# Two places for rounded output-projection weights in freed memory, a slot loaded during the attention, and changed seams in the expert stages

## The chip, the cores and the metric

The kernel runs on one core of one Trainium2 chip. The time is the device time of one execution in microseconds (us); lower is better. Everything is fp32 in and out; large projections use rounded fp32 parts.

## The reference

One sequence of 256 tokens, 1024 wide, passes a first block and then a second block of two layers. The first block (a mixer of pooling and attention, a gated feed-forward of width 2816 with a short convolution, an embedding gate) is not touched here. A layer of the second block, cut to what matters:

```python
proj = x @ w_in                      # layer 0: sparse attention; layer 1: latent attention
mix = attention(proj)                # 12 heads of 64
xa = cross_attention(proj, mem)      # 4 heads over 256 memory rows
y = concat([mix, xa]) @ w_out        # 1024 x 1024
x = layer_norm(ALPHA * x + y)
f = hier_moe(x)
x = layer_norm(ALPHA * x + f)

def hier_moe(x):                     # 4 groups of 4 experts, top 1 group, top 2 experts
    gate = ...                       # [token, 16], two entries per token not zero
    h = silu(x @ w_gate[e]) * (x @ w_up[e]) * gate[:, e]     # 1024 -> 512, for each e
    return sum_e h @ w_down[e]                               # 512 -> 1024
```

The weights of the 16 experts are 96 MiB (100.7 MB) a layer, and the kernel reads all of them.

## The kernel before, in words

**Rounded projections.** A projection with weights w is computed from a rounded high part `phi` (ScalarE's cast, L2445) and a rounded rest `plo` (VectorE's subtraction w - phi, L1674, "cut"). The weights come in pieces of 128 x 1024, numbered through the kernel. A piece lies at one of four places, place p % 4, and each place holds phi and plo of one piece. TensorE runs three kinds of products on it (phi, phi with the rest of x, plo; L989). ScalarE's cast of piece p waits (semaphore `s_pc`) until TensorE has used the piece that lay at the same place, p - 4. The order of each engine is written out by hand: the casts in ScalarE's program, the cuts in VectorE's, so each stands in line with evacuations, rotations and exponentials. The pieces that matter: n3 (118 to 121) and n5 (122), the last of layer 0's input projection; `oa` (123 to 130), layer 0's output projection; `m0` and on (131 to 138), layer 1's input projection; `ob` (139 to 146), layer 1's output projection. The first pieces of `oa` and `ob` are cast and cut before the attention, the rest after it. In layer 1 the first two come ahead of the projections of the latent attention (`project(n)`, with `turned_heads` behind them), the third and fourth between them.

**Expert weights.** Each expert matrix is loaded as two halves of 1 MiB, so a layer has 16 experts x 3 matrices x 2 = 96 halves. They go to 22 homes of 128 x 2048, 19 of which are used again in a cycle and 3 once (`ONCE`). Homes lie in the weight slots (slot0 to slot4, two homes each), in `arena` (the attention's work memory, homes in columns 0 to 10240), in the ring of the expert stage and in small buffers. `FIRST[i][n]` is the home of half n in layer i for n < 22. SyncE issues the 22 first loads in the order of the homes (`expert_loads`, from L830), with a wait in front of some: homes 1 to 4 for slots or early stages, 5 and 8 for counts of `s_pv` (the attention's products, from when the arena is free), 12 for slot 2, 14 for the end of the whole output projection (homes 14 to 17 are slot3 and slot4, where the rounded pieces lie: places 0 and 1 in slot3's memory, 2 and 3 in slot4's), 20 and 21 for the normed rows and the logits. Then it issues the reloads, half 22 to 95, each behind a wait on `wf`, TensorE's count of consumed halves; a reload waits for the half that used its home last.

**The expert stage for few tokens.** If no expert has more than 64 tokens, which is the case here, each expert works on 64 slots, and two experts p stand side by side in one pass; 8 passes of a gate projection and an up projection (`project`, L1425, 128 x 64 by 512 columns, fp32) and a down projection (`down`, L1454). In the order of TensorE's program, pass p is: gate(p), down(p-1), a small matmul for slots, up(p), in passes 1, 3 and 5 the `gather` of the next two pairs' rows, `scatter(p-1)`, then transposes of the middle product (L1500). The gather turns rows by one-hots (L1397) into banks that the down projection's result occupied, so it waits for ScalarE (`y0`, L2713) and VectorE (`y1`, L2263) to have copied it out, and its half 0 stands ahead of the scatter, half 1 behind it. The scatter (L1467) multiplies the rounded parts of the down result with rounded one-hots into four banks that add up the layer's sum. In the last pass ALPHA * x is added by `residual` (L1404) with an identity: its part 0 between the halves of up(7), its part 1 before down(7) and inside the scatter. The last down projection is split by columns, 2 x 512, and its scatter (L1473) and the statistics of the layer norm (L2200) follow half by half. VectorE makes the residual's part 1 (L2295) and then the last middle product (L2299).

Lines that the steps of the prediction touch and that the functions below don't hold: evacuations of projections L1656 and L1658 (VectorE), L2421 (ScalarE); masked scores L2047; exponentials L2661; first matmuls of the sparse attention L1097; projections of layer 1 L1602, turned heads L1618; expert logits L1347; gathered rows L2249 and copies of slots L2235; turned hidden rows L2736.

Of the kernel before, what the change touches and what calls it, by code (L numbers as in the profile page):

```python
# [86 lines left out]
FIRST = ([0, 1, 2, 3, 4, 5, 6, 19, *range(7, 19), 20, 21], [0, 5, 6, 1, 2, 3, 4, 19, *range(7, 19), 20, 21])  # L87
# [76 lines left out]
def build(nc, ins, out, const, onehot, scratch):  # L164
    ctx = ExitStack()
    with ctx:
# [14 lines left out]
        s_hi = sem("s_hi")  # L181
# [52 lines left out]
        with ExitStack() as same:  # L234
            arena_r = same.enter_context(nc.sbuf_tensor("arena_r", [128, 4096], F32R))
# [253 lines left out]

        def used(p, c):  # L490

            return s_pc, 2 * p + 1 + c
# [245 lines left out]
        def sync_program(e):  # L738
# [83 lines left out]

            def same_count(i, path):
# [6 lines left out]
            def expert_loads(i, held, after):  # L830

                s = s_m[i]
                for n in range(NHALF):
# [12 lines left out]
                    if n == 5:  # L846
                        e.wait_ge(s_pv, (40, 72)[i])
                    elif n == 8:
# [3 lines left out]
                    elif n == 14:  # L852
                        e.wait_ge(s_pc, 2 * units[name_of[held[2]]]["pieces"][1])
# [12 lines left out]
                for n in range(NHALF, 96):  # L866
                    e.wait_ge(s["wf"], half_done(half_before(i, n)))
                    expert_half(i, n)
                if after:
# [6 lines left out]
                    e.wait_ge(s["wf"], half_done(95))  # L876
# [16 lines left out]
            for i in range(2):  # L893
# [3 lines left out]
                for n, h, old in many_loads[i][NHALF:]:  # L897
# [7 lines left out]
                    expert_half(i, n, h)  # L905
# [9 lines left out]
        def tensor_program(e):  # L915
# [76 lines left out]
            def cut(p):  # L992
                e.wait_ge(s_cut, p + 1)
                return [a[:, 0:piece[p][2]] for a in pieces[p % 4]]
# [385 lines left out]
            def few_tokens(i, s):  # L1380
                def gather(m, hf):
# [4 lines left out]
                    elif hf == 0:  # L1386
                        e.wait_ge(s["pl"], m)
                        e.wait_ge(s["y0"], 2 * (2 * m - 1))
                        e.wait_ge(s["y1"], 2 * (2 * m - 1))
                    else:  # L1390
                        e.wait_ge(s["xa"], 2 * m + 1)
                        e.wait_ge(s["xb"], 2 * m + 1)
                    for b in range(2):
                        for c in range(2):
# [45 lines left out]
                def down(p):  # L1440
# [3 lines left out]
                    for part in range(2):  # L1444
                        for ee in range(2):
                            e.wait_ge(*half_loaded(i, half_number("d", p, ee, part)))
                        if p < 7:
                            blocks = [(f, hf) for f in (2 * part, 2 * part + 1) for hf in range(2)]
                        else:
                            blocks = [(f, part) for f in range(4)]  # L1450
                        for f, hf in blocks:
                            for ee in range(2):
                                o = f * 128 + ee * 64
                                ins_ = e.matmul(psum[2 + hf][64 * ee:64 * ee + 64, :], turned[:, o:o + 64],  # L1454
                                                down_view(i, p, ee, f, hf), start=(f == 0), stop=(f == 3))
                        ins_.then_inc(s["wf"])

                def scatter(p):
                    e.wait_ge(s["bb"], p + 1)
                    for hf in range(2):  # L1460
                        if p == 7 and hf:
                            residual(1, 1)
                        e.wait_ge(s["y0"], 2 * p + hf + 1)
                        e.wait_ge(s["y1"], 2 * p + hf + 1)
                        if p < 7:
                            for t in range(2):
                                ins_ = e.matmul(psum[4 + 2 * t + hf][:, :], hots[:, p % 2, t * 128:t * 128 + 128],  # L1467
                                                y_parts[t][:, hf * 512:hf * 512 + 512], start=(p == 0), stop=False)
                            ins_.then_inc(s["sc"])
                            continue  # L1470
                        for t in range(2):
                            for part in range(2):
                                ins_ = e.matmul(psum[4 + 2 * t + hf][:, :], hots[:, p % 2, t * 128:t * 128 + 128],  # L1473
                                                y_parts[part][:, hf * 512:hf * 512 + 512], start=False,
                                                stop=(part == 1))
# [5 lines left out]
                for p in range(8):  # L1481
# [20 lines left out]
                e.wait_ge(s["rl"], 2)  # L1502
                residual(1, 0)
                down(7)
                scatter(7)

            def many_tokens(i, s):
# [12 lines left out]
                def down(ex):  # L1520
                    for hf in range(2):
                        e.wait_ge(*half_loaded(i, half_number("d", ex // 2, ex % 2, hf), True))
                    hd = yes[ex % 2]
# [122 lines left out]
        def vector_program(e):  # L1646
# [22 lines left out]
            def cut(p0, p1):  # L1669
                for p in range(p0, p1):  # L1670
                    u, j, m = piece[p]
                    phi, plo = pieces[p % 4]
# [523 lines left out]
            def finish_summed(i, s):  # L2196
# [8 lines left out]
                e.wait_ge(s["sc"], 16)  # L2205
# [24 lines left out]
            def few_tokens(i, s):  # L2230
# [22 lines left out]
                def keep_down(p):  # L2253

                    e.wait_ge(s["gv"], 2 * p + 2)
                    for hf in range(2):
                        part = slice(hf * 512, hf * 512 + 512)
                        e.wait_ge(s["y0"], 2 * p + hf + 1)
# [10 lines left out]
                        e.scalar_tensor_tensor(y_parts[1][:, part], psum[2 + hf][:, :], slot_gate[:, p:p + 1],  # L2269
# [15 lines left out]
                for p in range(8):  # L2285
                    if p:
# [4 lines left out]
                        keep_down(p - 1)  # L2291
                    if p == 7:
# [741 lines left out]
```

## Time and profile before

| what | value |
|---|---|
| time, median of 3 runs | 1046.08 us (1045.98 to 1046.68) |
| profiled execution, its own time | 1041.19 us |
| its span | 1039.4 us |
| mean granted clock of TensorE | 0.996 |
| TensorE busy | 995.2 us, 96% |
| VectorE busy | 556.3 us, 54% |
| ScalarE busy | 403.8 us, 39% |
| GpSimd busy | 112.4 us, 11% |
| moved by DMA | 292.29 MB, mean 281 GB/s |

The rest of the page stands on one execution, the profiled one. The span is from its first to its last instruction; the execution's own time holds what lies around it too. A busy share is a mean over stages that differ: two stages of the second block, the expert stages (about 507 to 708 us and 825 to 1026 us), take nearly all of those bytes, and the attention stages before them take little.

Expert stages by the trace: layer 0 from 507.29 us (first L1425) to the statistics at 707.73, layer 1 from 824.92 to 1025.78. The attention of layer 0 starts at 422.91, that of layer 1 at 758.39.

### The profile page before, as it was taken

What the parts mean: (1) busy time and instruction counts of PE and PEld (TensorE: products, weight loads), DVE (VectorE), ACT (ScalarE), POOL (GpSimd) and SP (SyncE); (2) the same over time, 40 slices, a digit from 0 to 9 for tenths busy, and PEclk for the clock granted to TensorE, in tenths of its full rate; (3) what the DMA queues carried; (4) which work ended last, traced back from release to release, by engine and by line L of the source; (5) the groups of instructions that cost most, each with busy time, mean ns of one, the idle gap of its engine ahead of it and who ended that gap; (6) DMA issues with size and microseconds to landing.
All of it is one profiled execution on the core that took longest, in us unless ns stands there. A gap on an engine that the chain in (4) does not pass through costs nothing.

```text
span 1039.4 us, 15398 instructions
## 1 busy us (share of the span) xinstructions
PE 995.2 (96%) x5856; PEld 670.3 (64%) x5856; DVE 556.3 (54%) x1199; ACT 403.8 (39%) x791; POOL 112.4 (11%) x149
## 2 busy tenths in 40 slices
PE   7999999999999999899999999999999999999994
PEld 7978899999876888778634333337667733333331
DVE  5756656666447744765333333457665413434374
ACT  5565456656336455773212112123483312121220
POOL 0722101111001000250002000000131002000000
PEclk9999999999999999999999999999999999999998
DMA  9872676555355535409999999995348999999992
GB/s 328 206 244 86 208 231 222 179 195 211 122 202 195 161 116 202 184 8 362 420 421 410 422 421 420 423 404 207 135 181 317 372 423 410 420 422 421 422 411 107
DMA packets 94189, 292.29 MB, mean 281 GB/s; under 512 B 11214, under 2 KB 44158, under 8 KB 70558
## 3 DMA queue, kind: packets, MB, share of 16 engines
q1 hardware_dynamic: 93422, 289.54, 72.8%
q0 software_dynamic: 688, 1.71, 0.5%
q8 instruction: 49, 0.80, 0.3%
q14 instruction: 30, 0.25, 0.1%
HBM read 289.98 MB, written 1.25 MB: 280 GB/s over the span
## 4 chain that ended last, share of the span: by engine, by line
PE 81%; DVE 11%; issue 3%; DMA 2%; ACT 2%; POOL 0%; SPq 0%; DVEq 0%; POOLq 0%; ACTq 0%
PE ps L989 36%; PE ps L1425 16%; PE ps L1454 10%; DVE yTr L2263 4%; PE ps L1142 3%; PE ps L1097 2%; PE ps L1120 2%; PE ps L1397 2%; PE ps L931 2%; DMA w<-in_moe_w_down 1%; DVE plo L1674 1%; PE ps L1500 1%; PE ps L1270 1%; PE ps L938 1%; PE ps L1347 1%
## 5 line engine op out<-in xcount | busy, mean ns | idle before, releaser
L1674 DVE TENSOR_TENSOR plo<-w,phi 128x1024 fp32r<-128x1024 f32 (+3 forms) x147 | 177.0, 1224 | 127.7 <-ACT phi L2445 127.6
L2445 ACT CAST phi<-w 128x1024 fp32r<-128x1024 f32 (+3 forms) x147 | 148.6, 1034 | 132.8 <-PE ps L989 122.5
L1425 PE MATMUL ps<-w,arena 128*64 128x512 f32 x472 | 135.7, 595 | 0.2 <-DMA w<-in_moe_w_up 0.2
L989 PE MATMUL ps<-hTr,phi 128*128 128x256 f32 x472 | 131.1, 278 | 0.3 <-DVE yTr L1816 0.3
L989 PE MATMUL ps<-hTr,plo 128*128 128x256 f32 x472 | 130.5, 276 | 0.0
L989 PE MATMUL ps<-yTr,phi 128*128 128x256 f32 x472 | 130.5, 276 | 0.0
L2235 DVE CAST hots<-ps 128x256 fp32r<-128x256 f32 x16 | 6.8, 423 | 182.1 <-PE ps L1435 172.1
L989 PE MATMUL ps<-phi,hTr 128*128 128x512 f32 (+2 forms) x240 | 94.1, 392 | 0.8 <-issue 0.7
L989 PE MATMUL ps<-phi,yTr 128*128 128x512 f32 (+2 forms) x240 | 93.2, 388 | 0.0
L1425 PE MATMUL ps<-arena 128*64 128x512 f32 x280 | 89.3, 595 | 0.8 <-issue 0.7
L989 PEld LDWEIGHTS ps<-hTr,phi 128*128 128x128 f32 x472 | 88.6, 188 | 0.7 <-issue 0.4
L989 PEld LDWEIGHTS ps<-hTr,plo 128*128 128x128 f32 x472 | 88.7, 188 | 0.0
L989 PEld LDWEIGHTS ps<-yTr,phi 128*128 128x128 f32 x472 | 88.6, 188 | 0.0
L2263 DVE SCALAR_TENSOR_TENSOR yTr<-ps,small,yTr 32x512 fp32r<-32x512 f32 x112 | 83.7, 748 | 2.1
L1454 PE MATMUL ps<-w,ring 128*64 128x512 f32 x328 | 81.8, 593 | 0.8 <-ACT ring L2736 0.4
L1425 PEld LDWEIGHTS ps<-w,arena 128*64 128x64 f32 x472 | 41.3, 137 | 61.5 <-issue 60.2
L2713 ACT ACTIVATE yTr<-ps,small 128x512 fp32r<-128x512 f32 x60 | 36.7, 688 | 98.5 <-PE ps L1454 89.6
L2834 POOL TENSOR_TENSOR small<-small 128x1 f32<-128x1 f32 (+1 forms) x18 | 11.7, 650 | 460.7 <-DVE small L1716 355.8
L1454 PEld LDWEIGHTS ps<-w,ring 128*64 128x64 f32 x328 | 26.9, 137 | 45.7 <-issue 44.4
L989 PE MATMUL ps<-plo,hTr 128*128 128x512 f32 (+2 forms) x144 | 55.0, 382 | 0.0
L1425 PE MATMUL ps<-ring,arena 128*64 128x512 f32 x120 | 54.3, 595 | 0.0
L989 PEld LDWEIGHTS ps<-phi,hTr 128*128 128x128 f32 x240 | 45.1, 188 | 11.0 <-issue 2.7
(361 smaller groups left out, 1713.3 us busy)
## 6 DMA issues: line engine op xcount, KB each, us to landing
w<-in_moe_w_down SPq DMA_DIRECT2D x41, 1024.0 KB, 14.7
w<-in_moe_w_up SPq DMA_DIRECT2D x31, 1024.0 KB, 16.9
w<-in_moe_w_gate SPq DMA_DIRECT2D x28, 1024.0 KB, 15.1
w<-in_w_up SPq DMA_DIRECT2D x22, 1024.0 KB, 7.7
arena<-in_moe_w_gate SPq DMA_DIRECT2D x18, 1024.0 KB, 13.0
arena<-in_moe_w_up SPq DMA_DIRECT2D x17, 1024.0 KB, 11.5
arena<-in_moe_w_down SPq DMA_DIRECT2D x15, 1024.0 KB, 21.8
w<-in_w_out SPq DMA_DIRECT2D x6, 2048.0 KB, 9.7
```

The costliest lines, as they stand in the source:

```text
L931: e.matmul(bank[:, 0:width], ident, mask if width == 256 else ident, start=True, stop=True)
L989: ins_ = e.matmul(o, l[a], r[b], start=first and i == 0, stop=last and i == 2, skip_group_check=group)
L1097: ins_ = e.matmul(psum[2 * (u % 2) + j["half"]][:, q * 256:q * 256 + w], lq, kk, start=True, stop=True)
L1120: ins_ = e.transpose(bk[:, o * 128:o * 128 + 128], prob(j["J"])[:, c:c + 128], ident)
L1142: ins_ = e.matmul(ob[hp:hp + 64, t * 128:t * 128 + 128], *m[o], start=(o == 0), stop=(o == len(m) - 1))
L1397: ins_ = e.transpose(gathered(m, hf, b)[:, o:o + 128], x_block(t, 4 * hf + 2 * b + c), one_hots[:, t, :, t, :].bitcast(F32))
L1425: ins_ = e.matmul(bank[64 * ee:64 * ee + 64, :], xg[:, k, o:o + 64], half_view(i, kind, p, ee, ab)[:, c, :], start=(k == 0), stop=(k == 7))
L1454: ins_ = e.matmul(psum[2 + hf][64 * ee:64 * ee + 64, :], turned[:, o:o + 64], down_view(i, p, ee, f, hf), start=(f == 0), stop=(f == 3))
L1674: e.tensor_tensor(plo[:, 0:m], slots[u % 3][:, j * m:j * m + m], phi[:, 0:m].bitcast(F32), ALU.subtract).then_inc(s_cut)
L2263: ins_ = e.scalar_tensor_tensor(y_parts[t][other, part], psum[2 + hf][own_, :], slot_gate[own_, p:p + 1], y_parts[t][own_, part].bitcast(F ...
L2445: e.copy(pieces[p % 4][0][:, 0:m], slots[u % 3][:, j * m:j * m + m]).then_inc(s_cast)
L2713: ins_ = e.mul(y_parts[part][:, hf * 512:hf * 512 + 512], psum[2 + hf][:, :], slot_gate[:, p:p + 1])
```

## The change

Five edits.

1. Pieces of the two output projections `oa` and `ob` use four other places in turn: 0, 1 and two new ones, 4 and 5, in columns 6144 to 10240 of the arena (`place_of`; the rounded view `arena_r` is lengthened for them). `piece_at` finds the piece that lay at a place before, and casts wait for that one. Slot 4, homes 16 and 17, is then free once the last pieces before `oa` or `ob` at places 2 and 3 are used. `FIRST` gives halves to homes in another order, `FREED` is the order in which SyncE issues the first 22 loads, with homes 16 and 17 early; the four homes that hold rounded pieces (`PLACES`) each wait for one of the last four pieces of the output projection. In layer 1 homes 5 and 6 no longer wait for the attention.
2. In layer 1 the cast and the cut of `ob`'s third and fourth piece move from between the projections to after the attention. In layer 0 the first two casts of `oa` wait for other n3 pieces than before, by the new places.
3. In passes 1, 3 and 5 the order on TensorE becomes scatter half 0, gather half 0, scatter half 1, gather half 1, and the gather waits for the parts of the down result one bank at a time.
4. The last down projection of each layer has three parts of 512, 256 and 256 columns, the third in another bank. Its last two halves of weights (94 and 95) are each loaded as two halves of their columns, in runs of 1 KB. `residual(1, 0)` and `residual(1, 1)` stand between its first two parts; the scatter of the whole follows behind the third.
5. For p = 7 VectorE makes the middle product first and the residual's part 1 after it.

```diff
-FIRST = ([0, 1, 2, 3, 4, 5, 6, 19, *range(7, 19), 20, 21], [0, 5, 6, 1, 2, 3, 4, 19, *range(7, 19), 20, 21])
+TWICE = 94
+FIRST = ([0, 1, 2, 3, 4, 16, 17, 19, 5, *range(8, 16), 6, 7, 18, 20, 21],
+         [0, 5, 6, 1, 2, 3, 4, 19, 16, 17, 7, *range(10, 16), 8, 9, 18, 20, 21])
+FREED = ([*range(5), 16, 17, 5, *range(8, 16), 6, 7, *range(18, 22)],
+         [0, 16, 17, *range(1, 8), *range(10, 16), 8, 9, *range(18, 22)])
+PLACES = ((14, 15, 6, 7), (14, 15, 8, 9))
...
+        for a in (6144, 8192):
+            pieces.append([arena_r[:, b:b + 1024] for b in (a, a + 1024)])
+        heads = [first_piece(name) for name in ("oa0", "ob0")]
+        def place_of(p):
+            for p0 in heads:
+                if p0 <= p < p0 + 8:
+                    return (0, 1, 4, 5)[(p - p0) % 4]
+            return p % 4
+        def piece_at(at, p):
+            return max((q for q in range(p) if place_of(q) == at), default=None)
...
+        WHOLE = [(0, slice(0, 512), psum[2]), (1, slice(0, 512), psum[3])]
+        LAST = [WHOLE[0], (1, slice(0, 256), psum[3][:, 0:256]), (1, slice(256, 512), psum[1][:, 0:256])]
...
+            def last_halves(i, homes):
+                for piece in range(2):
+                    at = slice(256 * piece, 256 * piece + 256)
+                    for n, h in zip(range(TWICE, 96), homes):
+                        e.dma_start(halves[i][h].rearrange("p (c n) -> p c n", n=512)[:, :, at],
+                                    half_source(i, n)[:, :, at]).then_inc(s_tail if piece else s_wh[h], 16)
...
-                for n in range(NHALF):
+                for n in FREED[i]:
...
-                    if n == 5:
+                    if n == (5, 7)[i]:
                         e.wait_ge(s_pv, (40, 72)[i])
-                    elif n == 8:
+                    elif n == (8, 10)[i]:
                         e.wait_ge(s_pv, (48, 80)[i])
                     elif n == 12:
                         e.wait_ge(*consumed(held[2]))
-                    elif n == 14:
-                        e.wait_ge(s_pc, 2 * units[name_of[held[2]]]["pieces"][1])
+                    elif n in (16, 17):
+                        e.wait_ge(s_pc, 2 * piece_at(n - 14, heads[i]) + 2)
+                    elif n in PLACES[i]:
+                        e.wait_ge(s_pc, 2 * (heads[i] + 4 + PLACES[i].index(n)) + 2)
...
-                for n in range(NHALF, 96):
+                for n in range(NHALF, TWICE):
                     e.wait_ge(s["wf"], half_done(half_before(i, n)))
                     expert_half(i, n)
+                e.wait_ge(s["wf"], max(half_done(half_before(i, n)) for n in range(TWICE, 96)))
+                last_halves(i, [home(i, n) for n in range(TWICE, 96)])
...
                     for b in range(2):
+                        if m and hf == 0:
+                            e.wait_ge(s["y0"], 2 * (2 * m - 1) - 1 + b)
+                            e.wait_ge(s["y1"], 2 * (2 * m - 1) - 1 + b)
+                        elif m:
+                            e.wait_ge(s["xb" if b else "xa"], 2 * m + 1)
...
-                    for part in range(2):
+                    for part in range(2 if p < 7 else 3):
+                        if part == 1 and p == 7:
+                            e.wait_ge(s["rl"], 2)
+                            residual(1, 0)
+                            residual(1, 1)
...
+                        if part == 2:
+                            e.wait_ge(s_tail, 32 * (i + 1))
...
+                def last_scatter():
+                    e.wait_ge(s["bb"], 8)
+                    for n, (hf, at, _) in enumerate(LAST):
+                        e.wait_ge(s["y0"], 15 + n)
+                        e.wait_ge(s["y1"], 15 + n)
                         for t in range(2):
                             for part in range(2):
+                                ins_ = e.matmul(psum[4 + 2 * t + hf][:, at], hots[:, 1, t * 128:t * 128 + 128],
+                                                y_parts[part][:, hf * 512:hf * 512 + 512][:, at], start=False,
+                                                stop=(part == 1 and n != 1))
                         ins_.then_inc(s["sc"])
...
                     if p in (1, 3, 5):
-                        gather(p // 2 + 1, 0)
-                    if p:
+                        for hf in range(2):
+                            scatter(p - 1, (hf,))
+                            gather(p // 2 + 1, hf)
+                    elif p:
                         scatter(p - 1)
-                    if p in (1, 3, 5):
-                        gather(p // 2 + 1, 1)
...
-                e.wait_ge(s["rl"], 2)
-                residual(1, 0)
                 down(7)
-                scatter(7)
+                last_scatter()
...
-                e.wait_ge(s["sc"], 16)
+                e.wait_ge(s["sc"], 17)
...
+                    e.wait_ge(s["sl"], p + 1)
+                    e.wait_ge(s["wf"], block_done("u", p))
+                    e.tensor_tensor(middle, middle, psum[1][:, :], ALU.mult).then_inc(s["hm"])
                     if p == 7:
...
-                    e.wait_ge(s["sl"], p + 1)
-                    e.wait_ge(s["wf"], block_done("u", p))
-                    e.tensor_tensor(middle, middle, psum[1][:, :], ALU.mult).then_inc(s["hm"])
...
             for n in range(6):
                 project(n)
-                if n == 1:
-                    cut(p0 + 2, p0 + 4)
...
-            mixed("ob", 1, first_piece("ob0"), 4)
+            mixed("ob", 1, first_piece("ob0"), 2)
...
-                    if p >= 4:
-                        e.wait_ge(s_pc, 2 * (p - 4) + 2)
-                    e.copy(pieces[p % 4][0][:, 0:m], slots[u % 3][:, j * m:j * m + m]).then_inc(s_cast)
+                    old = piece_at(place_of(p), p)
+                    if old is not None:
+                        e.wait_ge(s_pc, 2 * old + 2)
+                    e.copy(pieces[place_of(p)][0][:, 0:m], slots[u % 3][:, j * m:j * m + m]).then_inc(s_cast)
...
-                if n == 1:
-                    cast(p0 + 2, p0 + 4)
...
-            cast(p0 + 4, p0 + 8)
+            cast(p0 + 2, p0 + 8)
```

VectorE's and ScalarE's copies of the last down result (L2263, L2713) follow its three parts in the same way, and the path for many tokens, which does not run on these inputs, is adapted.

## Rows read from the trace of the kernel before

**Rows 1.** The page: megabytes per microsecond in 40 slices; the chain by engine.
```profile
GB/s 328 206 244 86 208 231 222 179 195 211 122 202 195 161 116 202 184 8 362 420 421 410 422 421 420 423 404 207 135 181 317 372 423 410 420 422 421 422 411 107
...
PE 81%; DVE 11%; issue 3%; DMA 2%; ACT 2%; POOL 0%; SPq 0%; DVEq 0%; POOLq 0%; ACTq 0%
```

**Rows 2.** Waits of TensorE: total us, times, longest; entries at three lines.
```profile
PE ps L1397 <- DVE yTr L2263: 6.7, 6, 1.1
...
PE ps L1618 <- DVE arena L1658: 1.5, 2, 1.1
...
PE ps L1602 <- DVE hT L1656: 0.3, 1, 0.3
```

**Rows 3.** Timeline, end of layer 1: start, us, engine, work, count, [idle before, releaser].
```profile
1008.56 3.65 PE L1425 MATMUL ps<-w,arena 128*64 128x512 f32 x16 [0.19 <-DMA w<-in_moe_w_up]
...
1010.73 2.36 DVE L2295 SCALAR_TENSOR_TENSOR arena_r<-x,arena_r 128x1024 fp32r<-128x1024 f32 x2
...
1013.86 0.66 PE L1500 MATMUL ps<-cst,ring 128*128 128x128 f32 x4 [0.52 <-DVE ring L2299]
...
1019.25 3.65 PE L1454 MATMUL ps<-w,ring 128*64 128x512 f32 x16 [0.41 <-DMA w<-in_moe_w_down]
...
1024.57 1.18 PE L1473 MATMUL ps<-yTr,hots 128*128 128x512 f32 x4
...
1025.78 0.70 DVE L2200 BATCH_NORM_STATS2 small<-ps 128x6 f32<-128x512 f32 x1 [0.16 <-PE ps L1473]
```

**Rows 4.** Timeline, seam before layer 0's attention.
```profile
411.13 2.01 ACT L2445 CAST phi<-w 128x1024 fp32r<-128x1024 f32 x2 [4.10 <-DMA w<-in_w_out]
...
414.78 0.69 DVE L1656 COPY arena<-ps 128x512 f32<-128x512 f32 x1 [0.21 <-PE ps L989]
...
418.24 0.35 ACT L2661 ACTIVATE arena<-arena 128x180 f32<-128x180 f32 x1 [2.94 <-DVE arena L2047]
...
420.21 0.39 ACT L2421 ACTIVATE arena<-ps 128x256 f32<-128x256 f32 x1 [0.60 <-PE ps L989]
...
422.91 1.58 PE L1097 MATMUL ps<-arena 64*128 64x128 f32 x16 [1.43 <-ACT arena L2421]
```

**Rows 5.** Timeline, VectorE between the projections of layer 1.
```profile
742.89 2.36 DVE L1674 TENSOR_TENSOR plo<-w,phi 128x1024 fp32r<-128x1024 f32 x2 [0.86 <-ACT phi L2445]
```

**Rows 6.** Timeline, layer 0's gather in pass 1.
```profile
539.42 6.10 DVE L2263 SCALAR_TENSOR_TENSOR yTr<-ps,small,yTr 32x512 fp32r<-32x512 f32 x8
...
545.66 1.21 PE L1397 MATMUL ps<-one_hots,x 128*128 128x128 f32 x8 [1.10 <-DVE yTr L2263]
```

**Rows 7.** Timeline, SyncE's queue, waits and issues before layer 1's expert stage.
```profile
801.25 8.97 SPq L821 DMA_DIRECT2D w<-in_moe_w_down  x3
...
810.26 1.60 SPq L821 DMA_DIRECT2D w<-in_moe_w_up  x3
...
828.62 0.33 SPq L821 DMA_DIRECT2D spare<-in_moe_w_gate  x1
```

**Rows 8.** Windows: length; busy of PE, PEld, DVE, ACT, POOL; clock, DMA share, GB/s.
```profile
808.00:812.00 4.00, 4.00 (x27) 3.63 (x26) 2.00 (x5) 1.56 (x3) 0.09 (x1) 1.00 0.42 129
...
840.00:850.00 10.00, 9.67 (x48) 4.13 (x49) 0.55 (x5) 1.18 (x2) 0.00 (x0) 1.00 1.02 423
...
1012.00:1014.00 2.00, 1.49 (x7) 0.82 (x6) 1.77 (x2) 0.00 (x0) 0.00 (x0) 1.00 1.06 390
...
705.00:706.00 1.00, 1.00 (x5) 0.82 (x5) 0.38 (x1) 0.83 (x2) 0.00 (x0) 1.00 1.10 356
```

**Rows 9.** Timeline, end of layer 0.
```profile
689.39 1.20 PE L1404 MATMUL ps<-arena_r,turn_gate 128*128 128x512 f32 x4
...
696.28 0.66 PE L1500 MATMUL ps<-cst,ring 128*128 128x128 f32 x4 [0.96 <-DVE ring L2299]
```

**Rows 10.** The page: issues of one load, count, KB each, us to landing.
```profile
w<-in_w_up SPq DMA_DIRECT2D x22, 1024.0 KB, 7.7
```

**Rows 11.** Timeline, TensorE before layer 0's expert stage.
```profile
494.30 3.74 PE L1347 MATMUL ps<-wge,ring 128*128 128x128 f32 x32
```

More of the change, by code:

```diff
@@ L234, in build @@
         with ExitStack() as same:
-            arena_r = same.enter_context(nc.sbuf_tensor("arena_r", [128, 4096], F32R))
+            arena_r = same.enter_context(nc.sbuf_tensor("arena_r", [128, 10240], F32R))
         arena = sb("arena", [128, ARENA])
@@ L904, in sync_program @@
                         e.wait_ge(s["uf"], 8 * p + 8)
-                    expert_half(i, n, h)
+                    if n < TWICE:
+                        expert_half(i, n, h)
+                last_halves(i, [many_loads[i][n - 96][1] for n in range(TWICE, 96)])
                 if after:
@@ L993, in cut @@
                 e.wait_ge(s_cut, p + 1)
-                return [a[:, 0:piece[p][2]] for a in pieces[p % 4]]
+                return [a[:, 0:piece[p][2]] for a in pieces[place_of(p)]]
             def tok3_steps(bks, pair, n, p0, steps, each=2, rows=None, ready=None):
@@ L1447, in down @@
                         if p < 7:
-                            blocks = [(f, hf) for f in (2 * part, 2 * part + 1) for hf in range(2)]
+                            blocks = [(f, *WHOLE[hf]) for f in (2 * part, 2 * part + 1) for hf in range(2)]
                         else:
-                            blocks = [(f, part) for f in range(4)]
-                        for f, hf in blocks:
+                            blocks = [(f, *LAST[part]) for f in range(4)]
+                        for f, hf, at, bank in blocks:
@@ L1452, in down @@
                             for ee in range(2):
                                 o = f * 128 + ee * 64
-                                ins_ = e.matmul(psum[2 + hf][64 * ee:64 * ee + 64, :], turned[:, o:o + 64],
-                                                down_view(i, p, ee, f, hf), start=(f == 0), stop=(f == 3))
+                                ins_ = e.matmul(bank[64 * ee:64 * ee + 64, :], turned[:, o:o + 64],
+                                                down_view(i, p, ee, f, hf)[:, at], start=(f == 0), stop=(f == 3))
@@ L1456, in down, with scatter @@
                         ins_.then_inc(s["wf"])
-                def scatter(p):
+                def scatter(p, halves_=(0, 1)):
                     e.wait_ge(s["bb"], p + 1)
-                    for hf in range(2):
-                        if p == 7 and hf:
-                            residual(1, 1)
+                    for hf in halves_:
                         e.wait_ge(s["y0"], 2 * p + hf + 1)
                         e.wait_ge(s["y1"], 2 * p + hf + 1)
[L1465 to L1470, printed above, removed]
+                        for t in range(2):
+                            ins_ = e.matmul(psum[4 + 2 * t + hf][:, :], hots[:, p % 2, t * 128:t * 128 + 128],
+                                            y_parts[t][:, hf * 512:hf * 512 + 512], start=(p == 0), stop=False)
+                        ins_.then_inc(s["sc"])
@@ L1671, in cut @@
                     u, j, m = piece[p]
-                    phi, plo = pieces[p % 4]
+                    phi, plo = pieces[place_of(p)]
                     e.wait_ge(s_cast, p + 1)
@@ L2255, in keep_down @@
                     e.wait_ge(s["gv"], 2 * p + 2)
-                    for hf in range(2):
-                        part = slice(hf * 512, hf * 512 + 512)
-                        e.wait_ge(s["y0"], 2 * p + hf + 1)
+                    for n, (hf, at, bank) in enumerate(LAST if p == 7 else WHOLE):
+                        part = slice(hf * 512 + at.start, hf * 512 + at.stop)
+                        e.wait_ge(s["y0"], 2 * p + n + 1)
                         if p < 7:
@@ L2268, in keep_down @@
                             continue
[L2269 removed]
+                        e.scalar_tensor_tensor(y_parts[1][:, part], bank[:, :], slot_gate[:, p:p + 1],
                                                y_parts[0][:, part].bitcast(F32), ALU.mult,
@@ L2707, in keep_down @@
                     e.wait_ge(s["gv"], 2 * p + 2)
-                    for hf in range(2):
-                        e.wait_ge(s["wf"], block_done("d", p) - (p == 7 and hf == 0))
+                    for n, (hf, at, bank) in enumerate(LAST if p == 7 else WHOLE):
+                        e.wait_ge(s["wf"], 47 + n if p == 7 else block_done("d", p))
                         if p:
@@ L2712, in keep_down @@
                         for part in range(2 if p < 7 else 1):
-                            ins_ = e.mul(y_parts[part][:, hf * 512:hf * 512 + 512], psum[2 + hf][:, :], slot_gate[:, p:p + 1])
+                            ins_ = e.mul(y_parts[part][:, hf * 512 + at.start:hf * 512 + at.stop], bank[:, :],
+                                         slot_gate[:, p:p + 1])
                         ins_.then_inc(s["y0"])
```

16 lines of the change are left out of this document (5 added, 11 removed).

## The prediction, made before the changed kernel ran

> **What bounds the kernel now.** I read the page's slices first, then its chain, then TensorE's waits, and only then single stretches. The reader is to see two things at once in the slices and the chain [rows 1]. TensorE holds 81% of the chain. And in the two expert stages (slices 19 to 27 and 32 to 38) the transfers run at about 420 GB/s without a break. So there are two candidates for the bound there, and the waits say how near they are to each other. TensorE's list holds only small entries; those that this change touches are 6.7 us before the later gathers (L1397, six times) and 1.5 and 0.3 us before a turn of heads and a projection of layer 1 (L1618, L1602) [rows 2]. At the end of layer 1 TensorE waits 0.19 and then 0.41 us for weights [rows 3]. That is the important pair: TensorE consumes an expert half faster than the stream brings it, lives on the 22 halves loaded ahead, and has used up its lead exactly at the end. Whatever makes TensorE faster inside an expert stage is worth only what the stream gains too.
>
> **Seam before layer 0's attention (lost time).** The first two rounded pieces of oa take places 0 and 1. By the old numbering they stood in places 3 and 0, whose last users were the second and third piece of n3; now they wait for the third and the fourth, the last. ScalarE made both casts from 411.13 to 413.14, when their weights had landed [rows 4]. The last n3 piece is used up only when VectorE can evacuate it, at 414.78 [rows 4]. So the second cast starts at 414.8 and ends at 415.8 (half of 2.01 us for two), 2.7 us later. VectorE's cut of it (1.2 us, half of the 2.36 of two [rows 5]) ends at 417.0, and its evacuation, which stood at 414.78, slips to about 417.05, by 2.3 us. Behind it are queued the rotations, the masked scores of the compressed keys and, on ScalarE, the exponentials at 418.24, which waited 2.94 us for VectorE [rows 4]: no slack, so they slip by 2.3 too. ScalarE's evacuations behind them, which end the wait before the attention's first matmul at 422.91 (it had idled 1.43 us on ScalarE [rows 4]), had some 0.6 us of slack, as the last of them had itself idled 0.60 us on TensorE [rows 4]. I take a loss of 1.6 us. Bounds: 0, if the chain there has more room than I see, and 2.7, the whole delay of the cast.
>
> **Seam before layer 1's attention (gained time).** The cast and cut of ob's third and fourth piece leave the projections. On VectorE the cut stood there for 2.36 us, after 0.86 us of waiting for the cast [rows 5], ahead of an evacuation and the rotations for which TensorE then waits 1.1 us (the longer of the two L1618 waits) and 0.3 us [rows 2]. Both waits go: 1.4 us. Bounds 0.3 and 2.4 (the whole cut). The two casts and cuts reappear after the attention, where layer 0 already makes six in this order beside out-projection matmuls; I price them at 0. If that cover were gone, the third piece would be late by a cut, 1.2 us.
>
> **Gathers.** In passes 1, 3 and 5 TensorE is done at 544.56 and idles 1.10 us until VectorE's eight pieces of the down result end at 545.52, then does eight transposes (1.21 us) [rows 6] and four scatters (1.18 us for four such matmuls [rows 3]). Half of both no longer needs VectorE's second half and moves in front of it: 0.6 + 0.6 = 1.2 us a time, 3.6 a layer, if nothing else binds. VectorE is next late, with its share of the gathered columns. The bounds are 0 and 1.9 us a time.
>
> **The stream.** Slot 4 (homes 16 and 17) is loaded during the attention, when the queue is empty, in layer 1 also homes 5 and 6; two homes of the attention's memory come late instead. After the out-projection's last cut the queue still has ten halves to bring, as before. What changes there is one wait: home 14 was issued when the whole out-projection was over (the third of three issues that end at 810.22 [rows 7]), and the transfers were busy only 0.42 of 808 to 812 [rows 8], 2.3 us lost. Now 14, 15 and the two late homes follow piece by piece and the gap closes. But the first reload is issued at 828.62, when TensorE has used the first two halves [rows 7], and that time stays. Before, eight halves from 809.8 took 8 x 2.48 us (1.05 MB at 423 GB/s [rows 8]), to 829.6 after the same starting delay: the reload stood 1.0 to 1.1 us in the queue. That is all the stream can gain; the rest of the closed gap opens again as idle time ahead of 828.62. I take 1.1 us a layer, bounds 0 and 2.3. So of the 3.6 us from the gathers 2.5 turn into waits for weights, from the last down but one on.
>
> **The last pass.** Layer 1: the second half of the last up-projection starts with its weights, 1.1 us earlier than 1008.56. The middle product no longer stands behind VectorE's 2.36 us of residual at 1010.73; the transposes' 0.52 us wait goes [rows 3], 0.5 us (in layer 0 it is 0.96 [rows 9], 0.9). The residual's last matmuls lose their cover: two ran while the hidden rows were copied, two while VectorE finished. Now all four stand between two parts of the down-projection: 1.20 us a group [rows 9], 1.0 with the overlap of its neighbours, bounds 0 and 1.2. The 0.41 us wait at 1019.25 goes, since TensorE comes 0.6 us earlier to weights that come 1.1 us earlier and it needs only half of their columns. The narrow matmuls do the same columns: 3.65 us for both parts. From the start of the second half to the last statistics it is 6.53 us now (1019.25 to 1025.78 [rows 3]). After: 3.5 us of matmuls, then the first scatter, whose result VectorE sees 1.2 us after its start (1024.57 to 1025.78), then two statistics of 0.7 each beside the narrow scatters: 6.0 to 6.1. So the split saves 0.5 us, not half the tail, because all scatters now queue behind the last part.
>
> The last two halves are cut into runs of 1 KB. In 2 KB runs the transfers make 390 GB/s, in 1 KB runs (m1) 356, against 423 in the long runs [rows 8]. For 2.1 MB that is 5.9 instead of 5.4 us: landing gains 0.6 instead of 1.1 us, about 1018.2, while TensorE reaches the last part near 1019.8. So it is hidden, by 1.6 us.
>
> **Sum.** Layer 0: +1.6, then -1.1 - 0.9 + 1.0 - 0.5 = -1.5. Layer 1: -1.4, then -1.1 - 0.5 - 0.4 + 1.0 - 0.5 = -1.5. Together -2.8; I take -2.9, as layer 0's stream stood a little ahead. The profiled execution took 1041.19 us, 1.8 more than its span, and so would take 1038.3. The median of the three runs is 1046.08, 4.9 us above it; with the same difference the forecast is **1043.2 us**.
>
> **Rivals.**
> The stream doesn't bind. If the transfers gain as much as TensorE, the 2.5 us a layer are kept: -7.9, 1038.2. For it: only 0.6 us of waiting is seen before. Against: those waits lie exactly where a lead would run out, and the stream is at its rate all along.
> The stream gains nothing, so that the change does not do what its memory is freed for. If the reloads start no earlier, the two 1.1 go: -0.7, 1045.4. For it: the first reload hangs on TensorE alone. Against: it stood in the queue by my sum.
> The narrow matmuls don't halve, the case on the other side. If a pair of 256 columns took as long as one of 512, the last parts would cost 3.65 us more a layer: 7.3 - 2.9 = +4.4, 1050.5. It turns the sign once a pair takes 0.7 of the wide one. Against it: 32 fp32 matmuls of 128 columns take 3.74 us [rows 11], 0.12 each, in proportion.
> Short transfers pay their start one after another. Two transfers of 1 MB in 1 KB runs, issued together, land after 7.7 us [rows 10], of which 5.9 is data: 1.8 us of start and end. If each of the four halved transfers paid it in a row, two starts more, the last would land at 1018.2 + 3.6 = 1021.8, 2 us behind TensorE, in each layer: +1.1, 1047.2. Against: transfers of 2.48 us each now follow each other with no such gap. The Trainium skill speaks for this rival: DMA: Bandwidth & Descriptors, section Bandwidth, advises to batch to 1 MiB and more for 75% of peak, and fits 2.0 us plus the bytes at 436 GB/s to one transfer. By that estimate four of 0.52 MB take 12.8 us against 8.8 for two of 1.05 MB. The trace does not agree for queued transfers: it shows 2.48 us for 1 MB.
>
> **How the numbers follow.** The forecast gets 0.54, with its own range 1041.5 to 1044.7 (the bounds of the seam and of the stream partly offset). Stream free 0.13, stream without gain 0.23, narrow matmuls 0.06, starts in a row 0.04. A difference under 0.2% (2.1 us) can't be told from no change here. Faster than 1044.0: 0.46 of the forecast's share and 0.13, rounded to 0.60; slower than 1048.2: 0.07; within: 0.33. The range 1037.9 to 1047.0 takes in the first two rivals with their prices and leaves out the last two, 0.10, with the far ends of the bounds.
>
> **What would show it.** Right: ScalarE's exponentials near 420.5 and the attention of layer 0 at 424.5; no wait of TensorE at L1618 in layer 1's projections; transfers busy through the end of the out-projection and idle shortly before the first reload; TensorE's waits before L1397 down to some tenths and new waits for weights of 2 to 3 us in the last down-projections and the last up-projection of each layer; last statistics 6 us after the second part of the last down-projection starts. Wrong: the expert stage of a layer shorter by over 3 us or not shorter at all, L1454 pairs of 256 columns well over 0.22 us apart, or the attention of layer 0 starting at 422.9 as before.

## The result, and the profile after

The changed kernel takes 1066.48 us (median of 4 runs, 1063.94 to 1070.51) against 1046.03 us (4 runs): ratio 1.0195, 95% interval 1.0172 to 1.0219. It is slower by 20 us, and the forecast said faster by 3. Executions of one kernel come in two lengths some 5 us apart, which lie in the first block, the same code in both kernels (SyncE issues the load of w_ple, a late weight of that block, at 285.21 us in the profile of before and at 290.35 in that of after), so that like against like the loss is 22.6 us for the short ones and 23 to 24 for the long ones. So stages are compared by their lengths inside each trace.

| stage, from the traces | before | after |
|---|---|---|
| w_ple issue to the first matmul of layer 0's attention | 137.70 | 139.19 |
| layer 0: that attention, to the first out-projection matmul | 44.31 | 45.32 |
| layer 0: out-projection, to the first expert matmul | 40.07 | 40.10 |
| layer 0: expert stage, to the end of the first statistics | 201.17 | 199.83 |
| to the first matmul of layer 1's attention | 49.93 | 48.62 |
| layer 1: attention | 26.60 | 26.58 |
| layer 1: out-projection | 39.93 | 47.52 |
| layer 1: expert stage | 201.60 | 217.91 |

The last two lines hold the loss, 7.6 and 16.3 us; the others sum to -0.1. The page of after shows where to look: the slices' transfer rates, and the chain by engine.

```profile
GB/s 333 194 230 118 210 226 187 164 218 171 146 169 236 144 79 294 160 41 389 384 421 410 421 421 422 422 356 75 1 10 419 420 423 409 422 422 421 423 412 120
...
PE 78%; DMA 11%; DVE 6%; ACT 2%; issue 2%; SPq 1%; POOL 0%; DVEq 0%; POOLq 0%; ACTq 0%
```

Against [rows 1], slices 28 to 30 have fallen from 207, 135 and 181 GB/s to 75, 1 and 10, and DMA holds 11% of the chain instead of 2%. From 742 to 799 us, layer 1's attention included, next to nothing is transferred (1 GB/s), and from slice 31 to the last one the transfers run without a break. The timeline of after says why, in SyncE's loads and VectorE's cut of ob's third and fourth piece (start, time from the first one's start to the last one's end, work, count).

```profile
728.07 0.38 SPq L779 DMA_DIRECT2D w<-in_mla_w_uq  x1
734.96 0.34 SPq L779 DMA_DIRECT2D w<-in_mla_w_ukv  x1
796.82 2.36 DVE L1719 TENSOR_TENSOR arena_r<-w,arena_r 128x1024 fp32r<-128x1024 f32 x2 [0.41 <-ACT arena_r L2489]
799.21 0.37 SPq L779 DMA_DIRECT2D w<-in_w_out  x1
799.62 0.58 SPq L844 DMA_DIRECT2D spare<-in_moe_w_gate  x1
800.25 1.40 SPq L844 DMA_DIRECT2D w<-in_moe_w_gate  x3
```

SyncE's loads in the kernel before, which the prediction had not read for this stretch:

```profile
745.28 0.37 SPq L756 DMA_DIRECT2D w<-in_w_out  x1
745.69 0.58 SPq L821 DMA_DIRECT2D spare<-in_moe_w_gate  x1
751.74 0.34 SPq L821 DMA_DIRECT2D w<-in_moe_w_gate  x1
752.12 3.02 SPq L821 DMA_DIRECT2D w<-in_moe_w_up  x3
783.23 8.03 SPq L821 DMA_DIRECT2D arena<-in_moe_w_gate  x5
```

The load of w_out is that of ob1, the second half of the weights of layer 1's output projection. It goes into the slot of ob0, whose third and fourth piece the change now cuts only after the attention. The cut ends at 796.82 + 2.36 = 799.18, and the load is issued at 799.21. Counted from the load of w_ple, it comes 48.8 us later than before (508.86 against 460.07), and the 22 first expert loads stand behind it in SyncE's program. Of such a wait the Trainium skill says in DMA: Bandwidth & Descriptors, section Anatomy of one DMA — SWDGE (gpsimd) path, that "any semaphore wait happens on the issuing sequencer before dispatch". The trace agrees: SyncE issues nothing between 734.96 and 799.21, and 0.41 us after the load of w_out comes the first expert load.

What followed, in TensorE's waits from the out-projection on (total, times, longest) and in windows (length; busy of PE, PEld, DVE, ACT, POOL; clock, DMA share, GB/s), after:

```profile
PE ps L1462 <- DMA yT<-in_moe_w_up: 10.2, 1, 10.2
PE ps L1026 <- DVE plo L1719: 5.6, 1, 5.6
PE ps L1497 <- DMA w<-in_moe_w_down: 2.6, 2, 1.3
```

```profile
783.00:800.00 17.00, 16.80 (x122) 11.86 (x119) 9.60 (x27) 9.17 (x29) 5.20 (x5) 1.00 0.00 1
800.00:810.00 10.00, 4.43 (x19) 3.36 (x18) 1.93 (x2) 3.00 (x4) 0.00 (x0) 0.81 0.98 373
810.00:820.00 10.00, 10.00 (x39) 8.03 (x38) 7.68 (x12) 0.88 (x1) 0.91 (x1) 0.84 1.01 423
850.00:860.00 10.00, 1.80 (x6) 0.66 (x8) 0.00 (x0) 0.00 (x0) 0.00 (x0) 0.53 1.02 424
```

The out-projection waits 5.6 us for the cut of a piece whose weights came late, and the granted clock of these 20 us is 0.81 and 0.84. The other 2.0 of the 7.6 us go with that clock: in e4 below, TensorE waits 3.0 us at this place, the clock stays at 1.00, and the stage is 3.3 us longer. In the expert stage TensorE uses up what has come, waits 10.2 us for the first late half and 7.4 us more, in eight waits, for others. From then on the stream sets the pace: 2.1 MB of w_out and 100.7 MB of experts at about 415 GB/s are 248 us, from 799 to 1047; in the windows the rate falls from 350 GB/s before 1046 to 46 after 1048.

### The profile page after: what moved, and what is told of

Same layout as the page of the kernel before. It is cut to its first block, busy times and chain, and to the rows that moved or that the text cites. A ratio compares the mean times of both kernels' runs of the same rounds, so it can differ in the third digit from the quotient of the medians.

```text
span 1068.7 us, 15491 instructions
## 1 busy us (share of the span) xinstructions
PE 1008.4 (94%) x5896; PEld 683.6 (64%) x5896; DVE 555.8 (52%) x1201; ACT 404.0 (38%) x793; POOL 112.6 (11%) x149
## 4 chain that ended last, share of the span: by engine, by line
PE 78%; DMA 11%; DVE 6%; ACT 2%; issue 2%; SPq 1%; POOL 0%; DVEq 0%; POOLq 0%; ACTq 0%
PE ps L1026 34%; PE ps L1462 17%; PE ps L1497 8%; DMA w<-in_moe_w_up 5%; PE ps L1179 3%; DMA yT<-in_moe_w_up 3%; DMA spare<-in_moe_w_up 2%; PE ps L1134 2%; PE ps L1157 2%; PE ps L968 2%; PE ps L1434 1%; PE ps L1507 1%; SPq L844 1%; PE ps L1307 1%; PE ps L1644 1%
## 5 line engine op out<-in xcount | busy, mean ns | idle before, releaser
L1719 DVE TENSOR_TENSOR plo<-w,phi 128x1024 fp32r<-128x1024 f32 (+3 forms) x139 | 167.0, 1221 | 136.0 <-ACT phi L2489 135.9
L2489 ACT CAST phi<-w 128x1024 fp32r<-128x1024 f32 (+3 forms) x139 | 140.2, 1030 | 142.1 <-PE ps L1026 126.2
L1462 PE MATMUL ps<-w,arena 128*64 128x512 f32 x496 | 147.3, 598 | 13.0 <-DMA yT<-in_moe_w_up 10.2
L1462 PE MATMUL ps<-arena 128*64 128x512 f32 x256 | 100.6, 596 | 2.2 <-DMA hT<-in_moe_w_up 0.9
L1462 PEld LDWEIGHTS ps<-w,arena 128*64 128x64 f32 x496 | 45.6, 137 | 77.9 <-issue 76.9
L1026 PE MATMUL ps<-phi,yTr 128*128 128x512 f32 (+2 forms) x208 | 81.7, 393 | 5.6 <-DVE plo L1719 5.6
L1026 PE MATMUL ps<-phi,hTr 128*128 128x512 f32 (+2 forms) x208 | 81.9, 394 | 0.8 <-issue 0.7
L2757 ACT ACTIVATE yTr<-ps,small 128x512 fp32r<-128x512 f32 (+1 forms) x62 | 37.1, 674 | 104.2 <-PE ps L1497 91.2
L1497 PE MATMUL ps<-arena,ring 128*64 128x512 f32 (+1 forms) x176 | 57.4, 517 | 0.9 <-DMA ring<-in_moe_w_down 0.9
```

Source lines behind the costliest of these rows:

```text
L1026: ins_ = e.matmul(o, l[a], r[b], start=first and i == 0, stop=last and i == 2, skip_group_check=group)
L1462: ins_ = e.matmul(bank[64 * ee:64 * ee + 64, :], xg[:, k, o:o + 64], half_view(i, kind, p, ee, ab)[:, c, :], start=(k == 0), stop=(k == 7))
L1497: ins_ = e.matmul(bank[64 * ee:64 * ee + 64, :], turned[:, o:o + 64], down_view(i, p, ee, f, hf)[:, at], start=(f == 0), stop=(f == 3))
L1719: e.tensor_tensor(plo[:, 0:m], slots[u % 3][:, j * m:j * m + m], phi[:, 0:m].bitcast(F32), ALU.subtract).then_inc(s_cut)
L2489: e.copy(pieces[place_of(p)][0][:, 0:m], slots[u % 3][:, j * m:j * m + m]).then_inc(s_cast)
L2757: ins_ = e.mul(y_parts[part][:, hf * 512 + at.start:hf * 512 + at.stop], bank[:, :], slot_gate[:, p:p + 1])
```

## The experiments

The theory (A): the moved cut holds the load of ob1, and that holds SyncE's queue. Rival B: the new homes and the waits of homes 16 and 17, now first in the order, hold it. Rival C: the split tail and its short transfers cost the time. The kernel before, measured beside them, had a median of 1043.30 us for e1 to e4 and 1046.62 us for e5 to e8, and the expectations count from 1046.1; so the ratios and the stages decide, and not the medians.

**e1, the moved cut alone** on the kernel before:

```diff
-                if n == 1:
-                    cut(p0 + 2, p0 + 4)
...
-            mixed("ob", 1, first_piece("ob0"), 4)
+            mixed("ob", 1, first_piece("ob0"), 2)
...
-                if n == 1:
-                    cast(p0 + 2, p0 + 4)
...
-            cast(p0 + 4, p0 + 8)
+            cast(p0 + 2, p0 + 8)
```

> The kernel before with one edit alone: cast and cut of ob's third and fourth piece stand behind layer 1's attention; places, homes and everything else as before. Theory A (the load of ob's second slab waits for the cut of ob's fourth piece, and in SyncE's queue the expert loads of layer 1 wait behind it): all of the loss comes with it. The w_out load is issued near 794 us instead of 745, the out-projection waits 5 to 6 us for a cut, the expert stage of layer 1 gets 15 to 18 us longer; time 1064 to 1072 us. Rival B (the new homes and their waits in SyncE's order hold the queue): none of that is here, so within 2 us of 1046. Rival C (the tail in three parts, the loads in runs of 1 KB): within 2 us of 1046 as well.

Measured: 1066.13 us (2 runs), ratio 1.0221 (1.0186 to 1.0256). Out-projection 48.68 us, expert stage of layer 1 217.21. SyncE's timeline of e1, which has none of the new places:

```profile
793.74 0.37 SPq L756 DMA_DIRECT2D w<-in_w_out  x1
794.15 0.58 SPq L821 DMA_DIRECT2D spare<-in_moe_w_gate  x1
```

One edit, without a new home and without the split tail, brings the whole loss. B and C fall as causes of it.

**e2, layer 1 as before** (places, homes, order and cut of layer 1 restored in the changed kernel):

```diff
-        heads = [first_piece(name) for name in ("oa0", "ob0")]
+        heads = [first_piece(name) for name in ("oa0",)]
...
+                if n == 1:
+                    cut(p0 + 2, p0 + 4)
```

> The changed kernel with layer 1's places, homes, order of loads and cut as they were before; layer 0's new places and the edits of the expert stages stay in both layers. Theory A: the loss is gone. Layer 0 is as in the changed kernel (2.5 us lost before its expert stage, 1.3 won in it), layer 1's expert stage wins 1.5, its seam nothing: 1045.8 us, between 1044 and 1047.5. Rival B: gone here too, as layer 1's order is the old one. Rival C: most of the loss stays, 1055 or more.

Measured: 1043.09 us, ratio 0.9997 (0.9977 to 1.0018). The loss is gone. Layer 1's expert stage, with the edits 3 to 5 alone, takes 200.94 us, 0.66 less than before where 1.5 was expected. Of the 2.5 us expected ahead of layer 0's expert stage 1.5 are there, as the clock did not fall in its attention (last section).

**e3, the load of ob1 moved back in the queue:**

```diff
-            for name in ("uq", "ukv", "ob1"):
+            for name in ("uq", "ukv"):
...
+                    if i == 1 and n == 12:
+                        load("ob1")
```

> The changed kernel with one load moved in SyncE's queue: ob's second slab is issued behind the eleven expert loads that wait for nothing after the attention, and in front of the one for slot 2. Theory A: SyncE issues homes 0, 16, 17, 1 to 6 between 735 and 760 us and the stream is back, so the expert stage of layer 1 takes 199 to 200 us instead of 217; the slab itself is still issued only when the fourth piece is cut, so the out-projection's wait of 5 to 6 us for a cut and its low clock stay (7.6 us in all). Sum 1046.1 - 0.1 + 7.6 - 1.5 = 1052 us, between 1049 and 1055. Rival B: homes 16 and 17 still stand first and hold the rest, nothing changes, 1064 or more. Rival C: as B.

Measured: 1048.65 us, ratio 1.0050 (1.0024 to 1.0077). The expert stage is back at 199.52 us with homes 16 and 17 still ahead of the slots, so B is out here too. The out-projection stays long, 50.20 us, 10.3 more than before where 7.6 were expected: TensorE waits 7.6 us there, as from the issue of the load to the cast of its first piece 9.8 us pass instead of 7.8 in after.

```profile
PE ps L1028 <- DVE plo L1721: 7.6, 1, 7.6
```

So the loss is two separate ones with one cause: the stream's (e3 against after, 18.4 us of expert stage) and the out-projection's own.

**e4, the load of ob1 in two halves.** The first half of ob0's slot is free once its two early pieces are cut:

```diff
+            def load_half(h):
+                e.wait_ge(s_cut, first_piece("ob0") + 2 + 2 * h)
...
+            load_half(0)
...
+                    if i == 1 and n == 12:
+                        load_half(1)
```

> The changed kernel with the load of ob's second slab made in two halves: the first into the half of the slot that ob's first two pieces leave (they are cut before the attention), issued near 745 us ahead of the expert loads; the second behind the eleven expert loads, when the fourth piece is cut. Theory A: the stream and the out-projection are both back, as pieces five and six need only the first half: no wait above 1 us in the out-projection, expert stage of layer 1 199 to 200 us: 1046.1 - 0.1 - 1.5 = 1044.5 us, between 1041 and 1046.5. A part of A alone (the stream, not the cut): some 5 us of waiting for cuts stay, 1050. Rivals B and C: 1060 or more.

Measured: 1042.95 us, ratio 0.9994 (0.9976 to 1.0012). The stream is back, 200.44 us. The out-projection was to have no wait above 1 us and has one of 3.0, for a piece of the second half; it takes 43.20 us:

```profile
PE ps L1037 <- DVE arena_r L1730: 3.0, 1, 3.0
```

**e5, the second half ahead of homes 10 and 11:**

```diff
-                    if i == 1 and n == 12:
+                    if i == 1 and n == 10:
                         load_half(1)
```

> The kernel with the slab in halves (e4), and its second half issued ahead of the loads of homes 10 and 11 instead of behind them. In e4 that half took 8 us from its issue at 793.6 to the cast, sharing the queues with those two, and TensorE waited 3.0 us for a cut. If the sharing is the reason, the half lands some 3.5 us earlier, the wait falls below 1 us and the out-projection of layer 1 takes 40 to 41 us (43.2 in e4); the two loads go into time in which the stream stood idle, so the expert stage stays at 200 to 201 us. Sum 2.5 us less than e4. If the transfer itself takes that long, or the stream misses the two loads, nothing is won.

Measured: out-projection 40.32 us, no wait for a cut in it, expert stage 200.13. The half lands 5.1 us after its issue instead of 8.0, so the sharing was the reason. 1045.25 us, ratio 0.9999 (0.9978 to 1.0019), which can't show 2.5 us.

**e6, the seam of layer 0 as well:** VectorE's cut and ScalarE's cast of oa's second piece stand right ahead of the attention (the cut is shown, the cast moves alike).

```diff
-            cut(p0 + 5, p0 + 7)
+            cut(p0 + 5, p0 + 6)
...
+            cut(p0 + 6, p0 + 7)
             attention(1, 0)
```

> As e5, and in layer 0 the cast and cut of oa's second piece stand right ahead of the attention, behind the evacuation, the scores and the exponentials that they held up. My reading of the 1.5 us lost there (and 1 to 2.2 more where the clock fell after the wait): both casts of oa waited for n3's last pieces, with VectorE's evacuation in line behind the cut. Then 137.7 to 138.2 us up to the first matmul of the attention instead of 139.2, no fall of the clock behind it, and 44.3 to 44.8 for the attention. If the loss comes from the transfers of homes 16 and 17 or from elsewhere, it stays at 139.2. Sum with e5: 4 us under the kernel before, ratio 0.996.

Measured: 1043.41 us against 1046.62, ratio 0.9979 (0.9960 to 0.9998). The stage up to the attention takes 137.71 us, the attention 44.31, so this part was right; by its stages e6 is 3.5 us shorter than before: -1.6 and -1.1 in the expert stages, -1.3 at layer 1's seam, +0.4 in its out-projection. By its ratio and its stages it is the fastest of all kernels here, by little over what can be told from no change.

**e7, the gather alone, and e8, the tail alone**, on the kernel before:

```diff
                     if p in (1, 3, 5):
-                        gather(p // 2 + 1, 0)
...
+                        for hf in range(2):
+                            scatter(p - 1, (hf,))
+                            gather(p // 2 + 1, hf)
```

> The kernel before with the gather's halves behind the scatter's halves alone; places, loads and tail as before. Forecast's reading (the stream binds at the end of the expert stage): TensorE's 6.7 us of waits before the later gathers go, but no load comes earlier, and the time turns up again as waits for weights in the last passes: each expert stage 0 to 0.5 us shorter. Rival (the stream doesn't bind): each stage 3 to 3.6 us shorter.

```diff
-                    for part in range(2):
+                    for part in range(2 if p < 7 else 3):
...
-                scatter(7)
+                last_scatter()
```

> The kernel before with the last down-projection in three parts, its loads in runs of 1 KB, residuals between the parts, and VectorE's product ahead of the residual; gather, places and homes as before. Forecast's terms: product -0.5 and -0.9, residual +1.0, parts -0.5, so each expert stage 0 to 0.5 us shorter. If pairs of 256 columns don't take half, a stage is 3.6 us longer; if the halved transfers pay their start one after another, about 2 us longer.

Measured: e7 1046.62 us, ratio 1.0008 (0.9983 to 1.0032), expert stages 201.00 and 201.55 us; e8 1045.27, ratio 0.9995 (0.9971 to 1.0019), stages 200.59 and 201.06. TensorE's waits in e7's expert stages (L1397's 6.7 us are gone):

```profile
PE ps L1454 <- DMA w<-in_moe_w_down: 2.9, 3, 1.2
...
PE ps L1425 <- DMA w<-in_moe_w_up: 1.4, 3, 0.9
PE ps L1454 <- DMA ring<-in_moe_w_down: 1.3, 1, 1.3
PE ps L1454 <- DMA arena<-in_moe_w_down: 1.3, 1, 1.3
...
PE ps L1425 <- DMA ring<-in_moe_w_up: 0.9, 1, 0.9
```

These are 7.8 us of waits for weights in two layers, where before had 0.6 [rows 3]: what the gather wins, 3.6 us a layer, turns up as waiting for the stream.

## Why the prediction was wrong

**The step that failed** is the one on layer 1's moved pieces: "The two casts and cuts reappear after the attention, where layer 0 already makes six in this order beside out-projection matmuls; I price them at 0. If that cover were gone, the third piece would be late by a cut, 1.2 us." It counted VectorE's and ScalarE's time and not what waits for the cut. In layer 0 both halves of the projection's weights lie in slots of their own, and their loads are issued before the attention (from 401.06 us in the trace of before); in layer 1 ob1 follows ob0 in the same slot. It costs 7.6 us in the out-projection and, with the gains there taken off, 16.3 in the expert stage: 23.9. The trace of before would have told it: VectorE's cut [rows 5] ends at 742.89 + 2.36 = 745.25, and SyncE issues the load of w_out at 745.28. A load that starts when a cut ends moves with it. The step on the stream rests on the same gap: it has slot 4 "loaded during the attention, when the queue is empty", in layer 1 homes 5 and 6 too, and there 1 GB/s was moved. None of the rivals had it either.

**Layer 0's seam** was forecast at +1.6; five kernels with it show 139.15 to 139.21 us instead of 137.70, so +1.5. ScalarE's and VectorE's timelines of after show the two late casts and the evacuation behind them:

```profile
417.23 1.05 ACT L2489 CAST phi<-w 128x1024 fp32r<-128x1024 f32 x1 [5.06 <-PE ps L1026]
419.93 1.04 ACT L2489 CAST phi<-w 128x1024 fp32r<-128x1024 f32 x1 [1.64 <-PE ps L1026]
```

```profile
421.00 1.23 DVE L1719 TENSOR_TENSOR plo<-w,phi 128x1024 fp32r<-128x1024 f32 x1 [1.46 <-ACT phi L2489]
422.26 0.69 DVE L1701 COPY arena<-ps 128x512 f32<-128x512 f32 x1
```

From the load of w_ple on, the evacuation comes 2.3 us later than in [rows 4] (131.91 against 129.57), as the sum had it. Missed: the attention's own 1.0 us more, which is the clock (below). e6 shows that the delay was avoidable.

**Layer 1's seam**, forecast -1.4, came at -1.3: TensorE's longer wait at the turn of heads fell from 1.1 [rows 2] to 0.4 us, and the 0.3 us ahead of a projection are gone. After:

```profile
PE ps L1663 <- DVE arena L1703: 0.8, 2, 0.4
```

This gain was right, and it was the same edit that lost the 23.9.

**Expert stages.** Forecast -1.5 a layer. Layer 0 shows -1.3, and -1.6 in e4 to e6; layer 1 with its stream repaired shows -1.1 to -1.5 (e4 to e6). That the stream binds and eats the gather's 3.6 us was right (e7). The tail alone gives -0.6 and -0.5, where its terms summed to -0.4 in each layer. What the places add to the stream is e6 less e7 and e8 in layer 0, 0.8 us, and in layer 1 e5 or e6 less e2, 0.8 or 0.4, where 1.1 was said; the narrow matmuls and the runs of 1 KB cost nothing that is seen (e8). The sum for the last pass has a slip without effect: TensorE's wait for the last weights ended at 1019.25 [rows 3], which less 0.6 is 1018.65 and not 1018.2. TensorE's timeline of after has 32 matmuls of 256 columns in 3.77 us, as 16 of 512 took 3.65 [rows 3]:

```profile
1047.42 1.20 PE L1441 MATMUL ps<-arena_r,turn_gate 128*128 128x512 f32 x4
1048.55 3.77 PE L1497 MATMUL ps<-arena,ring 128*64 128x256 f32 x32
1052.25 2.11 PE L1518 MATMUL ps<-yTr,hots 128*128 128x512 f32 x12
```

With the load mended and nothing else (e5) the stages sum to -1.3 us against before, and to -2.5 without the fall of the clock in its attention, where the sum said -2.8. So nearly the whole error is one dependent load.

## What to carry to other kernels

When an instruction is moved past another stage, list who waits for its semaphore on every engine before pricing it by its own length; the consumer that matters is often a load that reuses the buffer, on a queue that holds everything issued behind it. In a trace it is found by looking for an issue that starts within a tenth of a microsecond of the moved instruction's end. Freeing one buffer early by using another one late only helps if nothing in front of it in the queue depends on the late one. Putting the late load behind the ones that are free kept the stream here but not the out-projection (e3); cutting it in two kept both (e5).

## What the runs showed of the hardware

The granted clock after a short wait was not the same from one execution to the next. In five kernels (after, e2 to e5), which are the same code up to there, TensorE waits 2.9 us ahead of layer 0's attention, as in the first line of each pair of windows here; what follows differs. After:

```profile
427.00:431.00 4.00, 1.46 (x16) 1.21 (x16) 3.56 (x18) 2.25 (x8) 0.00 (x0) 0.98 0.80 330
431.00:435.00 4.00, 4.00 (x26) 2.68 (x24) 2.08 (x12) 2.65 (x12) 0.00 (x0) 0.60 0.00 0
```

e2, where it stays at full speed:

```profile
427.00:431.00 4.00, 1.33 (x16) 1.21 (x16) 3.55 (x17) 2.28 (x7) 0.00 (x0) 1.00 0.73 301
431.00:435.00 4.00, 4.00 (x40) 2.98 (x38) 3.06 (x16) 3.55 (x16) 0.23 (x1) 1.00 0.00 2
```

In e3 it is 0.50 from 426 to 430, the lower of the two levels, 1.2 of 2.4 GHz, for all of that stretch. The attention takes 45.32 us (after), 46.50 (e3) and 45.49 (e5) where it fell and 44.31 in e2 and e4 where it didn't, so such a wait cost 0 to 2.2 us more than its length. The Trainium skill describes the clock's fall after a wait for data in TensorE: Matmul & The Clock Gate, section HAM oscillation — how this bites in real kernels; the traces agree that it happens, and show that the same wait need not bring it.
